# Scores of both heads of a pair issued together in the two softmax attentions of a streaming encoder

### Which function is being tuned?

```python
def mla_attend(q_args, kv_args, q_pos, k_pos):          # branch A, 8 heads
    q_nope, q_rope = q_args                              # 64 and 32 wide
    k_nope, k_rope, v = kv_args
    s = (jnp.einsum('bqhd,bkhd->bhqk', q_nope, k_nope)
         + jnp.einsum('bqhd,bkd->bhqk', q_rope, k_rope)).astype(jnp.float32)
    s = s * (A_NOPE + A_ROPE) ** -0.5
    s = jnp.where(chunk_visible(q_pos[:, None], k_pos[None, :]), s, -jnp.inf)
    p = jax.nn.softmax(s, axis=-1)
    return jnp.einsum('bhqk,bkhd->bqhd', p.astype(v.dtype), v)

def dsa_attend(topk, rel_bias, q_args, kv_args, q_pos, k_pos):   # branch C
    ...
    logits = (jnp.einsum('bqhd,bqjd->bhqj', q, k_sel).astype(jnp.float32) * D_C ** -0.5
              + jnp.moveaxis(bias.astype(jnp.float32), -1, 1))
    logits = jnp.where(valid[:, None], logits, -jnp.inf)
    p = jax.nn.softmax(logits, axis=-1)
    return jnp.einsum('bhqj,bqjd->bqhd', p.astype(v.dtype), v_sel)
```

### What does the change do?

The scores of units i and i + 1 are issued together in the even steps, in the order: 64-row product of head 0, of head 1, then (branch A) 32-row rotary product of head 0, of head 1, then the mask of head 0, of head 1. The odd steps issue no scores. Both wait once, for the probabilities of unit i - 1 instead of those of unit i - 2. In branch A the 64-row product now opens the accumulation and the rotary one follows. The sample units are also issued together, each one's own matmuls in the order of before. The other engines are unchanged.

```diff
--- before.py
+++ after.py
@@ -957,42 +957,49 @@
                 n0, q0 = l * N_UNIT + c * 34, l * N_PAIR + 5 * c
 
                 def scores(i):
-                    p, s, e = UNITS[i]
+
+
+                    p, s, _ = UNITS[i]
                     k0, w = keys(s)
-                    pe.wait_ge(S["probs_ready"], n0 + i + 2)
-                    if s == 4:
-                        alone(pe)
-                    bank = score_bank(c, i)
+                    pe.wait_ge(S["probs_ready"], n0 + i + 3)
                     if s < 4:
-                        h = 2 * p + e
-                        r, r4 = 64 * e, 32 * (h % 4)
-                        out = PS[:, bank, 0:w]
+                        qs = slice(P * s, P * s + P)
+                        outs = [PS[:, score_bank(c, i + e), 0:w] for e in range(2)]
+                        if c == 1:
+                            for e in range(2):
+                                mm(outs[e], qC[64 * e:64 * e + 64, p, qs], kC[64 * e:64 * e + 64, 0:w], start=True,
+                                   stop=True).then_inc(S["s_done"], 1)
+                            return
+                        for e in range(2):
+                            r = 64 * e
+                            mm(outs[e], qAn[r:r + 64, p, qs], kA[r:r + 64, p, 0:w], start=True, stop=False, skip_group_check=True)
+                        for e in range(2):
+                            h = 2 * p + e
+                            r4 = 32 * (h % 4)
+                            mm(outs[e], qAr[r4:r4 + 32, h // 4, qs], kr[r4:r4 + 32, 0:w], start=False, stop=False,
+                               skip_group_check=True)
+                        for e in range(2):
+                            mm(outs[e][:, w - P:w], ident_r[:], chunk_mask_r[:], start=False, stop=True,
+                               skip_group_check=True).then_inc(S["s_done"], 1)
+                        return
+                    alone(pe)
+                    for e in range(2):
+                        bank = score_bank(c, i + e)
+                        for j in range(4):
+                            h = 4 * e + j
+                            r = 64 * (h % 2)
+                            out = PS[32 * j:32 * j + 32, bank, 0:w]
+                            if c == 0:
+                                mm(out, qAn[r:r + 64, h // 2, SEQ:TOK], kA[r:r + 64, h // 2, k0:k0 + w], start=True, stop=False,
+                                   skip_group_check=True)
+                            else:
+                                ins = mm(out, qC[r:r + 64, h // 2, SEQ:TOK], kC[r:r + 64, k0:k0 + w], start=True, stop=True)
                         if c == 0:
-                            mm(out, qAr[r4:r4 + 32, h // 4, P * s:P * s + P], kr[r4:r4 + 32, 0:w], start=True, stop=False,
-                               skip_group_check=True)
-                            mm(out, qAn[r:r + 64, p, P * s:P * s + P], kA[r:r + 64, p, 0:w], start=False, stop=False,
-                               skip_group_check=True)
-                            mm(PS[:, bank, w - P:w], ident_r[:], chunk_mask_r[:], start=False, stop=True,
-                               skip_group_check=True).then_inc(S["s_done"], 1)
-                        else:
-                            mm(out, qC[r:r + 64, p, P * s:P * s + P], kC[r:r + 64, 0:w], start=True,
-                               stop=True).then_inc(S["s_done"], 1)
-                        return
-                    for j in range(4):
-                        h = 4 * e + j
-                        r = 64 * (h % 2)
-                        out = PS[32 * j:32 * j + 32, bank, 0:w]
-                        if c == 0:
-                            mm(out, qAn[r:r + 64, h // 2, SEQ:TOK], kA[r:r + 64, h // 2, k0:k0 + w], start=True, stop=False,
-                               skip_group_check=True)
-                        else:
-                            ins = mm(out, qC[r:r + 64, h // 2, SEQ:TOK], kC[r:r + 64, k0:k0 + w], start=True, stop=True)
-                    if c == 0:
-                        for j in range(4):
-                            out = PS[32 * j:32 * j + 32, bank, 0:w]
-                            ins = mm(out, qAr[32 * j:32 * j + 32, e, SEQ:TOK], kr[32 * j:32 * j + 32, k0:k0 + w], start=False,
-                                     stop=True, skip_group_check=True)
-                    ins.then_inc(S["s_done"], 1)
+                            for j in range(4):
+                                out = PS[32 * j:32 * j + 32, bank, 0:w]
+                                ins = mm(out, qAr[32 * j:32 * j + 32, e, SEQ:TOK], kr[32 * j:32 * j + 32, k0:k0 + w], start=False,
+                                         stop=True, skip_group_check=True)
+                        ins.then_inc(S["s_done"], 1)
 
                 def transposes(i):
                     pe.wait_ge(S["probs_ready"], n0 + i + 4)
@@ -1038,7 +1045,7 @@
                 if c == 0:
                     pe.wait_ge(S["sb_out"], l * 5 + 5)
                 for i in range(n + 4):
-                    if i < n:
+                    if i < n and i % 2 == 0:
                         scores(i)
                     if 2 <= i <= n + 1:
                         transposes(i - 2)
```

### What did one profiled run look like?

One profiled execution on the slowest core, in us unless ns is written; L12 is line 12 of the kernel. 1 busy time (PEld: TensorE's weight loads), 2 busy tenths in 40 slices (PEclk: granted clock), 3 DMA queues, 4 the chain that ended last, 5 costly groups with the idle time before them and its releaser, 6 DMA issues. The chain is left out here.

```text
span 3368.0 us, 54244 instructions
## 1 busy us (share of the span) xinstructions
PE 3191.4 (95%) x22974; PEld 2908.8 (86%) x22974; DVE 1541.3 (46%) x1857; ACT 960.8 (29%) x1519; POOL 1067.2 (32%) x499
## 2 busy tenths in 40 slices
PE   8999979989999989999999998899899999899997
PEld 7999977946777989999899998788467789799997
DVE  4554134742335446553265532257323454455522
ACT  3222233352223223222232222233422232322221
POOL 3444333302122333333333333333021223233342
PEclk9999989989999999999999999999899999899998
DMA  6222231201011231222212222222011112222221
GB/s 171 87 87 69 94 118 73 84 8 64 30 47 56 74 115 63 87 83 78 101 63 87 83 78 95 100 92 72 1 63 38 54 45 91 93 75 87 79 87 61
DMA packets 43103, 255.48 MB, mean 76 GB/s; under 512 B 6048, under 2 KB 6144, under 8 KB 26048
## 3 DMA queue, kind: packets, MB, share of 16 engines
q1 hardware_dynamic: 37008, 235.64, 19.7%
q0 software_dynamic: 5840, 17.50, 1.9%
q10 hardware_dynamic: 96, 0.08, 0.0%
HBM read 237.34 MB, written 15.85 MB: 75 GB/s over the span
## 5 line engine op out<-in xcount | busy, mean ns | idle before, releaser
L424 POOL TENSOR_TENSOR ring_r<-ring,piece_h 128x1024 fp32r<-128x1024 f32 (+1 forms) x240 | 631.1, 2631 | 1020.6 <-ACT piece_h L1106 1020.6
L424 POOL TENSOR_TENSOR ring_r<-ring,piece_m 128x1024 fp32r<-128x1024 f32 (+1 forms) x172 | 365.5, 2129 | 974.3 <-ACT piece_m L1106 974.1
L1106 ACT ACTIVATE piece_h<-ring 128x1024 fp32r<-128x1024 f32 (+1 forms) x240 | 274.7, 1146 | 1147.5 <-PE PS L626 1138.6
L621 PE MATMUL PS<-uT_r,piece_h 128*128 128x272 f32 x2688 | 555.0, 287 | 6.1 <-DVE sq L1508 6.1
L621 PE MATMUL PS<-u_l,piece_h 128*128 128x272 f32 x2688 | 554.8, 288 | 0.0
L626 PE MATMUL PS<-uT_r,ring_r 128*128 128x272 f32 x3328 | 449.9, 287 | 0.0
L626 PEld LDWEIGHTS PS<-uT_r,ring_r 128*128 128x128 f32 x3328 | 429.5, 188 | 0.0
L621 PEld LDWEIGHTS PS<-uT_r,piece_h 128*128 128x128 f32 x2688 | 421.6, 188 | 7.0 <-ACT piece_h L1106 7.0
L621 PEld LDWEIGHTS PS<-u_l,piece_h 128*128 128x128 f32 x2688 | 419.3, 188 | 0.0
L621 PE MATMUL PS<-act_l,piece_h 128*128 128x272 f32 x1408 | 292.1, 289 | 0.0
L621 PE MATMUL PS<-act_h,piece_h 128*128 128x272 f32 x1408 | 291.5, 288 | 0.0
(11 more groups left out here) (248 smaller groups left out, 4890.0 us busy)
## 6 DMA issues: line engine op xcount, KB each, us to landing
ring<-in_w_up SPq DMA_DIRECT2D x88, 1024.0 KB, 4.8
ring<-in_w_dn SPq DMA_DIRECT2D x64, 704.0 KB, 4.2
ring<-in_w_mg SPq DMA_DIRECT2D x48, 768.0 KB, 4.4
ring<-in_w_in SPq DMA_DIRECT2D x24, 1024.0 KB, 4.8
ring<-in_w_out SPq DMA_DIRECT2D x8, 1024.0 KB, 4.8
x_spill<-xT SPq DMA_DIRECT2D x2, 2176.0 KB, 9.0
xT<-x_spill SPq DMA_DIRECT2D x2, 2176.0 KB, 8.9
ring<-in_w_vb SPq DMA_DIRECT2D x4, 1024.0 KB, 4.8
```

The costliest lines, as they stand in the source:

```text
L424: nc.gpsimd.tensor_tensor(ring_r[:, ch[0] % NSLOT, at:at + n], w, hi, ALU.subtract).then_inc(S["w_low"], 1)
L621: mm(PS[:, 2 * u + b, 0:HALF], w, x[k][:, HALF * b:HALF * b + HALF], start=first and k == 0 and n == 0, stop=False)
L1106: A(buf[:, hs, 0:n], ring[:, ch % NSLOT, at:at + n], ACT.Copy).then_inc(S["w_high"], 1)
```

### How fast was the old version?

| | before |
|---|---|
| time, median of 3 runs | 3367.42 us (3365.28 to 3369.06) |
| profiled execution: its time, its span | 3369.84 us, 3368.0 us |
| TensorE busy | 3191.4 us (95%) |
| VectorE, ScalarE, GpSimd busy | 1541.3 us (46%), 960.8 us (29%), 1067.2 us (32%) |
| granted TensorE clock, mean | 0.975 |
| window 818 to 982 us (attention A, layer 0) | TensorE busy 163.85 of 164.00 us |
| window 982 to 1124 us (attention C, layer 0) | TensorE busy 138.56, VectorE 77.11, ScalarE 52.30 of 142.00 us |
| window 2620 to 2790 us (attention C, layer 1) | TensorE busy 165.22 of 170.00 us |

### What was expected?

The prediction took TensorE's own instruction stream as the bound. From 3367.4 us it subtracted 71 for paired scores and added 12 for tighter waits, giving 3308 us, between 3296 and 3328, with chance 0.96 of faster.

### Did it help?

The kernel now needs 1.4% less time.

| | before | after |
|---|---|---|
| time, median of 4 runs | 3367.49 us (3365.28 to 3369.06) | 3319.18 us (3317.21 to 3321.64) |
| ratio, 95% interval | | 0.9857 (0.984 to 0.9874) |
| span of the profiled execution | 3368.0 us | 3319.3 us |
| TensorE busy | 3191.4 us | 3116.9 us |
| VectorE, ScalarE busy | 1541.3, 960.8 us | 1546.0, 961.0 us |

A forecast was written before the change was run, and what follows sets the result against it.

The forecast's parts named there:

- the net gain of C: Last attention: pairing saves 24 us of score time there, against about 12 us of added waits, mostly in its widest pairs.
- That paired products overlap, and by how much: TensorE score products of two heads on different rows run side by side, halving 142.5 us: 71 us less, 47 and 24.
- 192 products per head: Count of score products, two records each, behind the 154 us that the three score lines are busy.
- That the rotary products might not overlap: Rival for the rope score products of the first attention: if only they failed to overlap, 3332 us; no separate chance given.
- That A would not wait: First attention: VectorE needs only about 0.85 us of bias per unit, so pairing should add no waits there.
- the waits in attention C: Last attention: both scores of a pair wait for the preceding odd unit's exponential, adding 12 us.
- The eight widest pairs: Last attention: 1 to 1.5 us of added wait for each, 10 us together, and 2 us for smaller pairs.
- The mask pass of a 512-wide unit: Last attention, VectorE: one of three passes of 0.69 us or more, 1.38 when disturbed, about 2.55 us per unit.
- The value products: Last attention: an ACT copy already holds them for 0.77 us once; no added wait was priced for them.

### Why was the prediction right about the gain, and wrong about the last attention?

**The main cause.** The kernel became 48.3 us faster (3367.49 to 3319.18 us) because the score products of the two heads of a pair run side by side on TensorE in attention A, the latent attention: two 512-wide float32 products on rows 0 to 63 and 64 to 127 take 1.06 us together, where one alone took 1.05. Each layer's A fell from 165.0 to 140.9 us, 48.1 us for both layers. With the pairing in A alone the kernel took 3320.2 us, the same as the full change. The time lies inside the predicted 3296 to 3328 us and 11 us above the predicted 3308, because A carries nearly all of the gain: of the 12 us that were forecast as the net gain of C, the sparse attention, 0.7 came.

**That paired products overlap, and by how much: right.** The prediction read it from the stick-breaking branch, which already issued two heads side by side, and forecast that the 154 us of the three score lines would halve, 71 us less, 47 of them in A. The lines went from 154.0 to 78.2 us, and A gave 48.1. With both heads put on the same rows, in the same order and banks, A took 164.1 and 165.5 us, and at full clock two 512-wide products took 1.91 us, so disjoint rows are needed. With the heads issued one after the other inside the pair nothing overlapped and A took 171.7 us, so the neighbours must be of equal form. The Trainium skill, TensorEngine Tiling (Array Packing), section Key Properties, says that different tiles can compute in parallel and that a change of the tiling mode drains TensorE. The traces agree with both: 1.06 us for two 64-row or two 32-row products, and 1.05 us for each product where a 32-row one was followed by a 64-row one on other rows and in another bank. (The prediction's "192 products per head" are the products of all heads and both layers; its sum isn't touched by that.)

**That the rotary products might not overlap: did not happen.** They take 1.06 us for two as well.

**That A would not wait: nearly right.** A's waits for other engines are 1.1 us in layer 0 (0.8 and 0.3). VectorE's part between the scores of a 512-wide unit and its exponential takes 0.95 us there, against 2.54 in C.

**The step that failed: the waits in attention C.** The prediction let C save 24 us of scores and lose 12 to waits, 6 per layer, and so forecast 3308 us. C's waits grew from 3.4 to 14.9 us in layer 0 and from 4.7 to 16.0 in layer 1, 22.8 us together. C took 141.4 and 139.9 us instead of 140.4 and 141.6: of 24 us, 0.7 were left. That term, 12 instead of 22.8, is nearly all of the 11 us between forecast and result. The mechanism was right. Without VectorE's mask pass (so that C attends to all keys) the changed kernel's C fell by 12.0 and 10.6 us, that of the kernel before only by 4.1 and 5.2, and pairing then made C 7 us per layer faster. The traces show four things that the size left out:

- The eight widest pairs were priced at 10 us and all smaller ones together at 2. In the trace 3.7 us of waits per layer lie between the scores of a 512-wide pair and those of the next pair; the other 11 or 12 us per layer lie behind narrower pairs. Five waits before scores in layer 0 amount to 6.4 us, and only one, 1.41 us, stands behind a 512-wide pair. The longest, 2.38 us, comes at C's second pair, behind a 128-wide one.
- The mask pass of a 512-wide unit was priced at 0.69 us, 1.38 when disturbed; for narrow units no disturbance was priced. Beside GpSimd's 4.9 us TENSOR_TENSOR a 128-wide mask pass took 3.79 us instead of 0.29 in layer 0 and 4.81 in layer 1, and behind these two stand the longest waits, 2.38 and 3.40 us. In the kernel before, the pass of that unit took 2.30 us in layer 0 and TensorE stayed busy through it. Over all mask passes the stretching grew from 4.5 to 8.5 us in layer 0 and from 6.8 to 9.9 in layer 1. What of the waits comes from it and what from the plain length of VectorE's chain, no run separates.
- The value products were left out. Their copy stands behind the exponential in ScalarE's order, and its wait grew from 2.1 to 6.0 us in layer 0. One wait for the normalisation, which also stands in VectorE's order, grew from 0.8 to 1.6 us.
- In layer 0 the granted clock fell in C too.

The last one, by the stretches of the changed kernel's C in layer 0, which have the granted clock as the third number from the end:

```profile
965.00:970.00 5.00, 3.70 (x17) 3.05 (x18) 2.53 (x9) 1.17 (x5) 1.18 (x1) 0.66 0.01 2
970.00:975.00 5.00, 4.57 (x34) 3.73 (x33) 1.65 (x5) 2.31 (x6) 2.36 (x1) 1.00 0.01 3
...
1020.00:1025.00 5.00, 5.00 (x32) 5.00 (x30) 1.76 (x7) 1.61 (x6) 0.00 (x0) 0.66 0.32 102
```

At a finer cut the clock is 0.50 from 966 to about 969.5 us and again from about 1020.7 to 1024. Both falls come right after a wait (2.38 us to 966.30, 1.41 us to 1019.11). TensorE was busy 126.4 us in this C and 123.6 us in layer 1's, where the clock stayed at 1.00: some 2.8 us. That is most of why C lost 1.0 us in layer 0 and gained 1.7 in layer 1. That the waits brought the clock down is read from their order in time, was not tested, and isn't the whole of it. The longer wait of layer 1, 3.40 us to 2612.85, was followed by full clock:

```profile
2613.00:2618.00 5.00, 4.68 (x34) 3.96 (x35) 2.83 (x8) 2.64 (x8) 0.34 (x1) 1.00 0.00 0
```

So was a wait of 2.23 us in layer 0 of the run in which ScalarE copied the transposed probabilities ahead of its exponential. The Trainium skill, TensorE: Matmul & The Clock Gate, section HAM oscillation — how this bites in real kernels, describes gaps in the matmul stream, there waits for transfers, that bring the clock to half. The traces agree only in part: half clock came after the waits of 2.38 and 1.41 us and not after those of 3.40 and 2.23.

**Could the lost part be had by the order on ScalarE?** Partly. With the copy ahead of the exponential in ScalarE's order the kernel took 3314.5 us, which the intervals don't separate from 3319.2. In its trace C took 137 us in both layers, 4.4 and 2.8 less, but the waits of the scores for the exponential rose from 6.4 to 10.0 us in layer 0: what remains is mostly the wait for VectorE's chain and the exponential behind it.

### What carries over to other kernels?

Small products gained here when neighbours had the same height, disjoint rows and different banks (one bank for both was not tried): order them form by form across the heads, not head by head. Before pairing a stage, follow one pair's whole round (both products, both heads' work on the next engine, the release of the banks) and hold it against TensorE's remaining work; TensorE was busy 98% or more of the time in both attentions before, but only the one whose next engine had room (VectorE busy 46 of 165 us against 77 of 140) kept its gain. Price the waits at every width and for every consumer that stands behind the slower engine in an in-order queue, not only at the widest pair, and look for instructions whose length changes with what runs beside them.

### What did the runs show of the hardware that was not expected?

- TensorE fell to half clock while it was busy without a gap. With A issued head by head, four float32 products of 64 or 32 rows ran one after the other, 4.2 us at 512 columns; after four of the eight stretches with 384 or 512 columns in layer 0 the granted clock was 0.50 for the next microseconds, after the other four it stayed at 1.00 (0.95 over the stage). A was 6.7 us per layer slower than in the kernel before, which ran the same products two at a time at 1.00. With the pairs on disjoint rows such a stretch is half as long, and the changed kernel's A kept 1.00. Why half of the stretches were spared stays open.
- A VectorE pass of two operands in SBUF, the mask pass of C, took up to 4.81 us instead of 0.29 beside a GpSimd TENSOR_TENSOR of 4.87 us. The reading of the scores from PSUM (L1710) and the row maximum (L1713) kept their lengths throughout C.
- Two products of equal height on the same rows, in two banks, took 1.91 us instead of 2.10 at 512 columns, but products of alternating height did not gain: 1.05 us each. Whether that 0.2 us comes from the heights or the banks, no run separates.
